# Both expert stages of a two-layer backbone: groups that mix two base and two further tiles

## The edit

The list of steps is new: four base groups, then 24 steps of two base tiles and two further tiles each. `SPREAD[j]` is the mixed step (0 to 23) of the further pair j; the first twelve pairs lie on the odd mixed steps, the others on the even ones. The order of experts in the base tiles is their number's. SyncE loads the base tiles of a step (four or two), GpSimd waits itself for the matmuls that free the buffers and loads the two further ones; TensorE waits for both before a mixed step. The ring, the number of steps, the number of tiles and the matmuls are as before. The mask of slots of a mixed step is made by two DVE instructions of half the size. A semaphore that SyncE used to release GpSimd is gone, and another is shared.

```diff
--- before.py
+++ after.py
@@ -1757,17 +1757,17 @@
 
         class SparseMoe:
 
-            BASE = NE // 4
-            SPREAD = [4, 9, 0, 6, 10, 2, 7, 11, 1, 5, 8, 3]
-            ORDER = [0, 1, 2, 3] + [g for n, x in enumerate(SPREAD) for g in (NE // 4 + x, 4 + n)]
             STEPS = NT // 4
+            MIXED = STEPS - N_EXTRA // 2
+            EVENLY = [8, 2, 5, 11, 7, 1, 4, 10, 3, 9, 6, 0]
+            SPREAD = [2 * x + 1 for x in EVENLY] + [2 * x for x in EVENLY]
 
             def __init__(self, l):
                 self.l = l
                 self.up_landed = [sem(f"moe{l}_up_landed{i}") for i in range(3)]
                 self.down_landed = [sem(f"moe{l}_down_landed{i}") for i in range(3)]
-                self.extra_up_landed = [sem(f"moe{l}_extra_up_landed{i}") for i in range(2)]
-                self.extra_down_landed = [sem(f"moe{l}_extra_down_landed{i}") for i in range(2)]
+                self.extra_up_landed = [sem(f"moe{l}_extra_up_landed{i}") for i in range(3)]
+                self.extra_down_landed = [sem(f"moe{l}_extra_down_landed{i}") for i in range(3)]
 
             def expert(self, e):
                 return t["exp_gate_up"][self.l, e], t["exp_w_down"][self.l, e]
@@ -1779,7 +1779,7 @@
                 sp.dma_start(tile[:, 2 * D:3 * D], source).then_inc(landed, 16)
 
             def load_ahead(self, sp, q):
-                up, down = self.expert(4 * self.ORDER[1] + q)
+                up, down = self.expert(self.base(1) + q)
                 self.load_up(sp, self.ahead[:, q, :], up, self.up_landed[1])
                 self.load_down(sp, self.ahead[:, q, :], down, self.down_landed[1])
 
@@ -1789,14 +1789,29 @@
                 self.load_down(sp, raw[j], down, self.down_landed[0])
 
             def extra(self, i):
-                return self.ORDER[i] >= self.BASE
-
-            def earlier(self, i):
-
-                return sum(1 for x in range(i) if self.extra(x) == self.extra(i))
+                return i >= self.MIXED
+
+            def base(self, i):
+                return 4 * i - 2 * max(0, i - self.MIXED)
+
+            def further(self, i):
+                return 2 * self.SPREAD.index(i - self.MIXED)
+
+            def numbers(self, i):
+                g = self.base(i)
+                return [g, g + 1, NE + self.further(i), NE + self.further(i) + 1] if self.extra(i) else [g, g + 1, g + 2, g + 3]
+
+            def own(self, i):
+                return 2 if self.extra(i) else 4
+
+            def landed_by(self, i):
+                return 16 * sum(self.own(x) for x in range(i % 3, i + 1, 3))
+
+            def further_by(self, i):
+                return 32 * ((i - self.MIXED) // 3 + 1)
 
             def run(self, prefetch, final):
-                l, order, steps = self.l, self.ORDER, self.STEPS
+                l, steps = self.l, self.STEPS
                 n = f"moe{l}_"
                 last_pair = steps // 2 - 1
                 with ExitStack() as scope:
@@ -1851,9 +1866,9 @@
                     slot_of, extra_of, over_of = route[:, R_IO:R_IO + SLOTS], route[0:NE, R_J:R_J + N_EXTRA], route[0:NE, R_TH:R_W]
                     names = ("route_landed", "router_landed", "shared_up_landed", "shared_down_landed", "scored", "scores", "turned_back", "x_back",
                              "x_low", "shared_up", "shared_act", "shared_hid", "shared_down", "masked", "placed", "places", "places_turned", "placesT",
-                             "slots", "gates", "gates_turned", "gatesT", "counts", "offsets", "extras", "extra_mm", "extra_ready",
+                             "slots", "gates", "gates_turned", "gatesT", "extras", "offsets", "extra_mm", "extra_ready",
                              "gathered", "xg_act", "xg_dve", "slots_turned", "slotsT", "up", "silu", "hidden", "hid_turned", "hidT",
-                             "y", "y_high", "y_low", "combined", "first_request_done", "extra_tile_free")
+                             "y", "y_high", "y_low", "combined", "first_request_done")
                     s = {k: sem(n + k) for k in names}
                     rows_of = lambda ap: ap[:, 0:2 * D].rearrange("p (r d) -> p r d", r=REQ)
                     rest = (ring[4], ring[5], ring[6]) if l else (spare, xg[0][:, :, :].rearrange("p k t -> p (k t)"), ring[4])
@@ -1884,23 +1899,17 @@
                             for i in range(1, steps):
                                 if l and i == 1:
                                     continue
-                                if self.extra(i):
-                                    sp.wait_ge(s["up"], i - before + 1)
-                                    sp.sem_inc(s["extra_tile_free"], 1)
-                                    sp.wait_ge(s["y"], 2 * (i - before + 1))
-                                    sp.sem_inc(s["extra_tile_free"], 1)
-                                    continue
-                                g, seen = 4 * order[i], self.earlier(i)
+                                g = self.base(i)
                                 wait(sp, s["up"], i - before + 1)
-                                for q in range(4):
+                                for q in range(self.own(i)):
                                     if 4 * i + q == shared_at:
                                         sp.wait_ge(s["shared_up"], 1)
-                                    self.load_up(sp, tile(i, q), self.expert(g + q)[0], self.up_landed[seen % 3])
+                                    self.load_up(sp, tile(i, q), self.expert(g + q)[0], self.up_landed[i % 3])
                                 wait(sp, s["y"], 2 * (i - before + 1))
-                                for q in range(4):
+                                for q in range(self.own(i)):
                                     if 4 * i + q == shared_at:
                                         sp.wait_ge(s["shared_down"], 1)
-                                    self.load_down(sp, tile(i, q), self.expert(g + q)[1], self.down_landed[seen % 3])
+                                    self.load_down(sp, tile(i, q), self.expert(g + q)[1], self.down_landed[i % 3])
                             sp.wait_ge(s["y"], 2 * (steps - 2))
                             if l:
                                 sp.wait_ge(moes[1].last_stored, 32 * 3)
@@ -1933,17 +1942,15 @@
                             down_rows = t["exp_w_down"].rearrange("l e p x -> (l e p) x")
 
                             def rows(i, q, at, table, landed):
-                                j = 4 * (order[i] - self.BASE) + q
+                                j = self.further(i) + q - 2
                                 pool.indirect_dma_start(tile(i, q)[:, at], None, table, bass.IndirectOffsetOnAxis(ap=rows_at[:, j:j + 1], axis=0),
-                                                        bounds_check=DEPTH * NE * P - 1, oob_is_err=False).then_inc(landed[self.earlier(i) % 2], 16)
-                            for i in range(steps):
-                                if not self.extra(i):
-                                    continue
-                                pool.wait_ge(s["extra_tile_free"], 2 * self.earlier(i) + 1)
-                                for q in range(4):
+                                                        bounds_check=DEPTH * NE * P - 1, oob_is_err=False).then_inc(landed[i % 3], 16)
+                            for i in range(self.MIXED, steps):
+                                pool.wait_ge(s["up"], i - before + 1)
+                                for q in (2, 3):
                                     rows(i, q, slice(0, 2 * D), pair_rows, self.extra_up_landed)
-                                pool.wait_ge(s["extra_tile_free"], 2 * self.earlier(i) + 2)
-                                for q in range(4):
+                                pool.wait_ge(s["y"], 2 * (i - before + 1))
+                                for q in (2, 3):
                                     rows(i, q, slice(2 * D, 3 * D), down_rows, self.extra_down_landed)
 
                         @block.scalar
@@ -2028,11 +2035,13 @@
                             dve.wait_ge(s["route_landed"], 16)
 
                             def slots(i):
-                                g = 4 * order[i]
-                                shape = [P, REQ, 4, SLOTS]
+                                own = self.own(i)
                                 out = S[i // 2 % 2][:, :, i % 2 * P:i % 2 * P + P].rearrange("p r (q x) -> p r q x", q=4)
-                                tt(out, pos[:, :, g:g + 4].unsqueeze(3).to_broadcast(shape), slot_of.unsqueeze(1).unsqueeze(1).to_broadcast(shape),
-                                   ALU.is_equal).then_inc(s["slots"], 1)
+                                for q in range(0, 4, own):
+                                    g, shape = self.numbers(i)[q], [P, REQ, own, SLOTS]
+                                    made = tt(out[:, :, q:q + own, :], pos[:, :, g:g + own].unsqueeze(3).to_broadcast(shape),
```

(26 more changed lines are left out.)

## The program it belongs to

```python
def moe(h, router_w, router_bias, w_gate, w_up, w_down, s_gate, s_up, s_down):
    t = h.reshape(-1, dim)
    scores = jax.nn.sigmoid((t @ router_w).astype(jnp.float32))
    _, idx = lax.top_k(scores + router_bias.astype(jnp.float32)[None, :], TOP_K)
    w_sel = jnp.take_along_axis(scores, idx, axis=-1)
    w_sel = w_sel / jnp.sum(w_sel, axis=-1, keepdims=True) * ROUTED_SCALE
    gates = jnp.zeros((n_rows, N_EXPERTS), jnp.float32).at[jnp.arange(n_rows)[:, None], idx].set(w_sel)
    hidden = jax.nn.silu(jnp.einsum("td,edf->tef", t, w_gate)) * jnp.einsum("td,edf->tef", t, w_up)
    routed = jnp.einsum("tef,efd->td", hidden * gates[..., None].astype(hidden.dtype), w_down)
    shared = (jax.nn.silu(t @ s_gate) * (t @ s_up)) @ s_down
    return (routed + shared).astype(h.dtype).reshape(bsz, n_tok, dim)
```

## The kernel as it stood

| what | value |
|---|---|
| the profiled execution's own time, and its span | 1148.22 us, 1146.2 us |
| gate-and-up matmuls (L2203), layer 0, first and last start | 216.3, 601.9 us |
| gate-and-up matmuls (L2203), layer 1, first and last start | 832.7, 1124.0 us |
| PE busy in 216 to 608 us (392 us) | 321.13 us |
| PE busy in 832 to 1142 us (310 us) | 285.72 us |
| DMA share, 14 us slices of layer 0 from 230 us on: those below 0.95 | 0.66 (342), 0.87 (370), 0.75 (426), 0.92 (454), 0.89 (510) |
| DMA share, 10 us slices of layer 1 from 842 to 1122 us: those below 0.95 | 0.84 (1002), 0.94 (1072) |
| gate-and-up matmuls waiting for weights, layer 0, the three named | 8.6 and 8.4 us, 3 waits |
| bytes moved by DMA, whole span | 400.58 MB, mean 349 GB/s |

### One profiled run, no edit

How to read it: one execution, slowest core, us unless ns; L and a number is a source line. 1 busy time by engine, 2 the same in 40 slices (tenths; PEclk the granted TensorE clock), 3 DMA queues, 4 the chain that set the end, 5 groups by cost and what they waited for, 6 DMA issues and landing times. The chain is left out here.

```text
span 1146.2 us, 24463 instructions
## 1 busy us (share of the span) xinstructions
PE 946.8 (83%) x10328; PEld 665.4 (58%) x10328; DVE 549.0 (48%) x1108; ACT 331.3 (29%) x721; POOL 228.4 (20%) x240
## 2 busy tenths in 40 slices
PE   4789898988959959969854975795999999999984
PEld 0776686655635636636532973694856656565652
DVE  7753436554635848737536438335522222232224
ACT  1453424222313313202114236433212222122212
POOL 3000001031413313414301200000123442342410
PEclk8899997998989979989987887897789999999998
DMA  9968399899998998999998789898589999999993
GB/s 363 366 234 319 131 404 335 321 407 408 382 411 297 366 409 324 364 409 328 398 409 336 235 269 418 346 387 322 220 322 402 417 392 416 407 375 411 372 415 135
DMA packets 116637, 400.58 MB, mean 349 GB/s; under 512 B 32417, under 2 KB 49673, under 8 KB 90289
## 3 DMA queue, kind: packets, MB, share of 16 engines
q1 hardware_dynamic: 69584, 312.39, 69.3%
q0 software_dynamic: 28208, 61.02, 14.0%
q10 hardware_dynamic: 18736, 25.61, 6.2%
HBM read 467.66 MB, written 21.36 MB: 427 GB/s over the span
## 5 line engine op out<-in xcount | busy, mean ns | idle before, releaser
L2088 DVE TENSOR_TENSOR moe_y_low<-PS,moe_y_high 128x512 fp32r<-128x512 f32 x112 | 76.3, 690 | 141.9 <-ACT moe_y_high L1951 141.7
L1951 ACT ACTIVATE moe_y_high<-PS 128x512 fp32r<-128x512 f32 x112 | 66.9, 598 | 219.2 <-PE PS L2253 219.2
L2136 PE MATMUL PS<-moe_slots,moe_x_high 128*128 128x256 f32 x448 | 116.6, 297 | 3.8 <-DVE moe_slots L2034 2.4
L1937 POOL DMA_INDIRECT raw<-in_exp_gate_up,moe_extra_rows x64 | 66.7, 1043 | 258.2 <-SPq L1889 201.0
L2136 PE MATMUL PS<-moe_slots,moe_x_low 128*128 128x256 f32 x448 | 111.4, 286 | 0.0
L2136 PEld LDWEIGHTS PS<-moe_slots,moe_x_high 128*128 128x128 f32 x448 | 86.5, 193 | 18.7 <-issue 15.0
L2170 PE MATMUL PS<-moe_y_high,moe_slotsT 128*128 128x512 f32 x224 | 93.4, 417 | 2.9 <-DVE moe_y_low L2088 2.9
L2170 PE MATMUL PS<-moe_y_low,moe_slotsT 128*128 128x512 f32 x224 | 88.6, 395 | 0.0
L2136 PEld LDWEIGHTS PS<-moe_slots,moe_x_low 128*128 128x128 f32 x448 | 87.0, 194 | 0.0
L1937 POOL DMA_INDIRECT raw<-in_exp_w_down,moe_extra_rows x64 | 68.5, 1071 | 57.4 <-SPq L1891 42.7
L1981 ACT ACTIVATE moe_silu<-PS 128x128 f32<-128x128 f32 x56 | 15.6, 278 | 199.1 <-PE PS L2203 195.9
(11 more groups left out here) (511 smaller groups left out, 1954.0 us busy)
## 6 DMA issues: line engine op xcount, KB each, us to landing
moe_tile<-in_exp_gate_up SPq DMA_DIRECT2D x76, 1024.0 KB, 11.8
moe_tile<-in_exp_w_down SPq DMA_DIRECT2D x76, 512.0 KB, 17.3
raw<-in_exp_gate_up SPq DMA_DIRECT2D x32, 1024.0 KB, 13.6
moe_tiles_ahead<-in_exp_gate_up SPq DMA_DIRECT2D x20, 1024.0 KB, 9.7
raw<-in_exp_w_down SPq DMA_DIRECT2D x32, 512.0 KB, 19.2
part_slices<-in_ada_w SPq DMA_DIRECT2D x30, 512.0 KB, 7.6
G<-in_ada_w SPq DMA_DIRECT2D x22, 512.0 KB, 11.5
moe_tiles_ahead<-in_exp_w_down SPq DMA_DIRECT2D x20, 512.0 KB, 11.7
```

The lines of the kernel that those rows point to most:

```text
L1937: pool.indirect_dma_start(tile(i, q)[:, at], None, table, bass.IndirectOffsetOnAxis(ap=rows_at[:, j:j + 1], axis=0), bounds_check=DEPTH * ...
L1951: copy = lambda o, i: act.activation(o, i, ACT.Copy)
L2088: tt(Yl[:, at], PS[:, h, :], Yh[:, at].bitcast(F32), ALU.subtract).then_inc(s["y_low"], 1)
L2136: mm = pe.matmul(out, x[:, r, 2 * c + j, :], S[p % 2][:, r, :], start=(r == 0 and h == 0), stop=(r == 1 and h == 1), skip_group_check=True)
```

## Expected

Both stages were taken as close to bound by DMA, with only idle time to win: 1149.8 - 8 (layer 0) + 1 (layer 1) = 1143 us, and smoother waiting made it 1142 us, range 1130 to 1152.

## On the chip

Change in run time: -1.4%.

The changed kernel takes 1135.33 us (median of 4 runs, 1130.76 to 1137.04), beside 1149.78 us before on the same chip. The ratio is 0.986, with a 95% interval of 0.9818 to 0.9901. The profiled execution took 1136.0 us, its span is 1134.2 us, 12.0 us shorter than before.

A forecast was written before the change was run, and what follows sets the result against it.

The forecast's parts named there:

- The kernel is bound by DMA in both stages, and what can be won is its idle time: Both layers: weight streaming is close to bound by DMA, bytes and matmuls stay, only idle DMA time can be won.
- Idle time comes from bursts, 15 us of loads for one pair of steps and 30 us for the next, and the change evens them to 23 us: Both layers: full further groups ask for 30 us, empty ones 15 us; after, two mixed steps mostly ask for 23 us.
- one with an empty group asks for 15 us, the ring can't run further ahead: Before, a pair of steps with an empty further group loads for 15 us, then DMA idles (0.66 and 0.75).
- Layer 0 wins 8 us: Layer 0: five low slices lack 14 us together, 6 us stay idle in light runs, so 8 us won.
- the two runs of three light steps: Layer 0, mixed steps 0 to 2 and 12 to 14, two tiles each: DMA still idles 6 us.
- Layer 1 loses 0 to 2 us: Layer 1: some 6 us of new idle time against about 5 us back at the end, 0 to 2 us lost.
- The early light run: Layer 1: 7.6 us of load per 10 us step costs some 6 us of new idle time.
- The smaller last pair of steps: End of layer 1: six tiles in place of eight give about 5 us back.
- The slower side: Light runs idle DMA like empty groups in both layers, layer 1 loses 6 us: about 1155 us; slower had chance 0.15.

## Afterwards

### Why the prediction was right: idle DMA time was won, but for another reason than the one given

**The main cause.** The DMA share below is the mean busy share of the 16 DMA engines. Before, a further group that no expert needs holds four of the eight buffers of layer 0 and loads nothing. While TensorE works on the base group in front of it, DMA has no free buffer with a transfer due and runs dry until those matmuls free the next four: its share was 0.03 from 346 to 349 us, right after TensorE had waited for it at 337 us. With two base tiles in every mixed step each step leaves two tiles to be loaded ahead, so DMA has a reserve. With the empty groups alone mixed the kernel took 1136.09 us (0.9863 of the kernel before); with the groups in use alone mixed, 1147.58 us (0.9975). The change took 1135.33 us (0.986).

**The kernel is bound by DMA in both stages, and what can be won is its idle time: right.** The bytes stayed at 400.58 MB, the busy time of DMA at some 1031 us, and the span fell by 12.0 us. TensorE's busy time did not fall (946.8 to 953.3 us). Its granted clock did not bring the gain either: 0.93 of full speed over the stage of layer 0 before, 0.92 after.

**Idle time comes from bursts, 15 us of loads for one pair of steps and 30 us for the next, and the change evens them to 23 us: wrong.** The changed kernel with the used further tiles in the old pairs of steps, so with the same 15 and 30 us, took 1138.11 us, 0.9859 of the kernel before: the whole gain without the evening. The step that failed is "one with an empty group asks for 15 us, the ring can't run further ahead". The first half and the second half of such a pair are not alike: four tiles then none leaves no reserve, two and two does, at the same 15 us. Evenness does count at the extreme: with all used tiles in the first ten mixed steps the kernel took 1161.35 us. So that the time fell near the forecast is in part luck: the change was chosen to even the load, and it won because every step it made holds two base tiles.

**Layer 0 wins 8 us: right in sign, too small.** It won 12.2 us (385.6 to 373.4 from the first to the last gate-and-up matmuls). The prediction had taken 14 us of idle time off and put 6 back for the two runs of three light steps (steps that load two tiles). That term was mis-sized: over the first of these runs DMA was still behind and idled nothing (shares of 1.02 to 1.04 in every 14 us slice from 244 to 342 us), and over the second it was at 0.98 and over. The only slices from 230 us on under 0.95 are at 0.83 and 0.94 (384 and 398 us) and lack 3.8 us of 28. They lie between the two runs, behind 11.1 us in which TensorE waited for ScalarE, and ScalarE for a transfer of the side work.

**Layer 1 loses 0 to 2 us: it won 1.3.** The early light run was to cost 6 us and cost 2.2 (0.90 and 0.94 at 860 and 870 us). The smaller last pair of steps was to give back 5 us, and none of it shows in the time. The last step now waits for its own gate and up weights, and when they had landed, at 1105.8 us, its 64 gate-and-up matmuls took 6.5 us, at a granted clock of 0.50 for most of them; before they took 3.6 us at 1.00. That alone is 2.9 us. The idle time of the old order, some 4 us in the low slices, was not taken off in the sum. So the terms were wrong and nearly cancelled, and the small difference is luck. That this stage had lacked less than layer 0 fits its ring of three steps, one more than in layer 0; no run varied the ring.

**The slower side, that light runs idle DMA as much as the empty groups did and the kernel takes 1155 us: not met.** They idled next to nothing in layer 0 and 2.2 us in layer 1.

**What it was not.** With GpSimd released by TensorE itself, and nothing else changed, the kernel before took 1149.74 us, 0.9984 (0.9964 to 1.0003) of its time. Nor was it that a step in use gets its four tiles through two queues side by side: that is what the kernel with only the groups in use mixed has, and its 0.9975 (0.995 to 0.9999) leaves at most half a per cent for it. In that kernel the stage of layer 1 was 286.3 us against 291.3 before, in one profile each; so something small may be won there, which these runs don't settle.

**What stays open.** Runs of the same kernel on one chip differ by up to 12 us (1141.84 to 1153.96 us with the used groups alone mixed), and the untouched code between the stages took 228 to 243 us in the profiles, 243 us where the clock granted in it was 0.81 and 228 us in two where it was 0.83 and 0.84, though 235.5 us in another with 0.83. Single profiles of a stage are so much less sure than the ratios. They also don't divide the gain as the ratios do: with the empty groups alone mixed, layer 0 was 6.8 us and layer 1 2.3 us shorter than before, where the change won 12.2 and 1.3, and the rest lay between the stages. Which of the two stages the gain of the empty groups is in, and how much, is shown less surely than the gain itself. Nor is all idle time gone in that kernel: its DMA share was 0.79 from 370 to 384 us. The changed kernel in an order with no three light steps side by side took 1125.23 us, 0.9787 (0.9747 to 0.9828) of the time before, some 8 us under the change. The two intervals overlap, its stages were only 2.7 us each shorter, and whether a more even order is worth something beyond the mixing stays open.

The Trainium skill, Perfetto Trace Analysis, section Optimization Strategy, reads a gap that repeats on the engine that should be saturated as a possible lack of buffers for the next tile. The trace agrees in the gap (shares of 0.66, 0.87 and 0.75 in the 14 us slices at 342, 370 and 426 us), and the runs add that the buffers were there, and were held by groups with nothing to load.

### What to carry to other kernels

Work whose size is known only at run time should not have whole steps of a ring to itself: an empty step holds buffers that no load uses, and in a ring of two steps that is half of them. Mix sure and unsure work in every step, so that each one freed starts a load. Before a sum of bytes per stretch is trusted, look in fine slices at what DMA does in the microseconds right after the consumer has waited for it. Here a full share there meant that bandwidth was short, and an empty one that no buffer with a load due had been released.

### What the runs showed of the hardware that was not expected

A wait costs TensorE more than its length. In the trace after, TensorE did nothing from 377.7 to 388.8 us:

```profile
388.39 0.38 ACT L1550 ACTIVATE side_slices<-PS 128x256 f32<-128x256 f32 x1 [12.64 <-DMA s_into_state<-side_slices]
388.83 1.08 PE L1639 MATMUL PS<-G,moe_columns 128*32 128x128 f32 x16 [11.15 <-ACT side_slices L1550]
```

TensorE waited for a copy of ScalarE, and this for the store of the side work from the same buffer, which had been issued at 357.2 us; the weights were not what it waited for. The granted clock was 0.50 (1.2 GHz of 2.4) from 384 to 393 us, 0.70 until 396 us and 1.00 after:

```profile
384.00:387.00 3.00, 0.00 (x0) 0.00 (x0) 0.00 (x0) 0.00 (x0) 0.00 (x0) 0.50 1.04 425
387.00:390.00 3.00, 1.17 (x17) 0.76 (x18) 0.00 (x0) 0.87 (x2) 0.00 (x0) 0.50 1.02 408
390.00:393.00 3.00, 3.00 (x9) 2.52 (x10) 0.65 (x3) 0.38 (x1) 0.00 (x0) 0.50 0.79 273
393.00:396.00 3.00, 3.00 (x19) 1.63 (x22) 2.87 (x5) 0.77 (x2) 0.00 (x0) 0.70 0.50 182
396.00:399.00 3.00, 3.00 (x58) 1.61 (x54) 2.96 (x6) 1.53 (x4) 1.04 (x2) 1.00 0.78 249
```

The down matmuls that followed the wait at 337 us in the kernel before took 1061 ns (median) where 592 ns is usual. In the trace after, DMA was full during the wait and ran dry behind it (0.79 from 390 us, 0.50 from 393 us): the buffers for its next loads come free only as TensorE goes on, 11 us late and then at half the clock. So by the trace what DMA still idles in the changed layer 0 hangs on a side transfer; no run here moved that transfer, so this is not shown by an experiment.

The loads moved 415 GB/s over the 14 us from 314 us on in the kernel before, and 425 GB/s in the best 3 us above. A full DMA share did not always bring this: from 850 to 860 us of the kernel after, at a share of 1.00, they moved 360 GB/s. The Trainium skill, DMA: Bandwidth & Descriptors, section Where 436 GB/s comes from, gives about 358 GB/s, half of a stack's 716 GB/s, as what binds loads from HBM. The trace, with one core at work, doesn't agree: its 415 and 425 GB/s are above that. The 425 GB/s that the same section names as measured does fit the best of them.
